# A gated recurrence's pair scores: both half groups of a level placed in one run on TensorE

## The chip, the cores and the metric

The kernel runs on one core of one Trainium2 chip. The metric is the device time of one execution in microseconds (us); three executions of the kernel before give a median of 2510.89 us. A measurement of this kernel can tell about 0.2% (5 us) from no change.

## What is computed

The kernel is a two-layer diffusion trunk: an mLSTM and an RWKV branch in layer 0, a gated recurrence (HGRN) and a long convolution (Hyena) in layer 1. The change lies in the gated recurrence alone. Cut to that, the reference is:

```python
def hgrn_chunk_scan(inputs, S):            # 4 heads, 2 directions, head width 128
    def step(S, blk):
        qc, vc, kc, gc = blk
        b = jnp.cumsum(gc, axis=2)
        o = jnp.einsum('bhtd,bhde->bhte', qc * jnp.exp(b), S)
        pair = jnp.exp(jnp.where(mask, b[:, :, :, None] - b[:, :, None], -jnp.inf))
        A = jnp.einsum('bhtd,bhtsd,bhsd->bhts', qc, pair, kc)
        o = o + jnp.einsum('bhts,bhse->bhte', A, vc)
        b_end = b[:, :, -1]
        S = jnp.exp(b_end)[..., None] * S + jnp.einsum('bhsd,bhse->bhde', kc * jnp.exp(b_end[:, :, None] - b), vc)
        return S, o
```

The sequence has 256 context tokens and 1024 latent tokens. The matrix A, the pair scores of a chunk, is what the moved instructions make.

## The kernel before, in words

`stage_hgrn` (L2663) works in chunks of 128 tokens: 2 context and 8 latent chunks, 10 in all (`SLOTS`). A unit is one head and one direction; there are 8 (`U`). The stage is one long list of slots, 90 in all: in slot `s`, TensorE does chunk `i = s % 10` of the scan of unit `u = s // 10 - 1` and, at the same time, prepares the pair scores of the next unit, `w = u + 1`.

The pair scores of a unit are made in levels 0 to 7. At level n below 7, two tokens of a chunk are paired whose positions first differ in bit n, so a level needs only small blocks of the 128 by 128 score matrix: blocks of 32 by 32 up to level 5, 64 by 64 at level 6, and 32 by 32 for the diagonal (level 7). One level covers 8 latent chunks in two half groups of 4 chunks. `scores(w, n, g)` makes the half group g of level n (L2863) in one of three PSUM banks, taken in turn. In this text S0 and S1 are the half groups 0 and 1. A unit has its levels in its slots 1 to 8; slots 0 and 9 of a unit have none. So there are 64 slots with an S0 and an S1: 8 in each of the 8 units `w`.

VectorE makes the operands of a level: `gaps` (L3055, L3056) and `scale` (L3075, L3076), with ScalarE's exponential (L2966) between them. It also takes the scores out of PSUM by a masked copy, `merge` (L3089), once for each half group, and does the recurrence's `finish_chunk`: the state (L3102) and the output y (L3110 or L3112). Its order in a slot is gaps, finish_chunk of the slot before, merge of S0, scale, merge of S1.

TensorE's order in a slot is written out by hand in the loop at the end of `_(pe)`. Its parts are T, the transpose of the decayed keys (L2885); S0; O, the outputs' two products (L2894, L2895), which wait for the y of the slot before; S1; and U, the update of the state (L2908). Between these stand filling products: projections of coming heads (L2834, and L2825 for v), which depend on nothing in the slot. `part(1)` to `part(4)` issue each about a quarter of a slot's filling products. What the scores wait for is this:

```python
                    if g == 0 and n < L:
                        pe.wait_ge(sig["scaled"], (L + 2) * w + n + 1)
                    if m >= RING:
                        pe.wait_ge(sig["merged"], m - RING + 1)
```

Here `m` counts half groups over all units, two for a level, and `RING` is 3. S1 waits only for a free bank, that is for the merge of the S0 one level earlier; VectorE does that merge ahead of the `scale` for which S0 of the same level has already waited.

Of the kernel before, what the change touches and what calls it, by code (L numbers as in the profile page):

```python
# [504 lines left out]
def scan_order(direction, chunks, ctx_chunks):  # L505

    if direction == 0:
        return list(range(chunks))
    return list(range(ctx_chunks))[::-1] + list(range(ctx_chunks, chunks))[::-1]
# [2153 lines left out]
def stage_hgrn(p, arena, hT, w_dram, mix, shared):  # L2663
# [57 lines left out]
    ends_in = lambda f: min(s for s in due if due[s] >= fills[f][3])  # L2721
    column_of = dict(pieces)
    slot_of = {name: n for n, (name, _) in enumerate(pieces)}
    in_order = [(name, head) for name, head in first_of if name != "turn"]

# [11 lines left out]
    def blocks(n, d):  # L2737


        size = max(32, 1 << n) if n < L else 32  # L2740
        if n == L or 2 << n <= size:
            return [(at, at, size) for at in range(0, C, size)]
        return [(at + d * size, at + (1 - d) * size, size) for at in range(0, C, 2 * size)]
# [6 lines left out]
    with ExitStack() as local:  # L2750
# [17 lines left out]
        with nc.Block() as block:  # L2768
# [34 lines left out]
            @block.tensor  # L2803
            def _(pe):
                done = [0]

                def fill():
                    for f, (name, head, part, _) in enumerate(fills):
                        if f >= BANKS:
                            pe.wait_ge(sig["fill_copied"], f - BANKS + 1)  # L2810
                        bank = p.psum[:, FILL + f % BANKS, :]
                        if name == "turn":
                            pe.wait_ge(sig["normed"], head + 1)
                            for t in range(4):
                                last = nc.tensor.transpose(bank[:, t * P:(t + 1) * P], y[:, head % 2, 4 * part + t, :], p.const("ident"))
                            last.then_inc(sig["fill_ready"], 1)
                            yield
                            continue
                        w = weight[:, slot_of[name]]
                        if f == first_of[name, head]:  # L2820
                            pe.wait_ge(weight_loaded[slot_of[name]], 16 * (head + 1))
                        if name == "v":
                            for t in range(*part):
                                for kk in range(KT):
                                    last = nc.tensor.matmul(bank[:, (t - part[0]) * P:(t - part[0] + 1) * P], hT[:, kk, t * P:(t + 1) * P],  # L2825
                                                            w[:, kk, :], start=(kk == 0), stop=(kk == KT - 1))
                                    if t == part[1] - 1 and kk == KT - 1:
                                        last.then_inc(sig["fill_ready"], 1)
                                    if kk % 4 == 3:
                                        yield  # L2830
                        else:
                            first, width = part[:2]
                            for kk in range(KT):
                                last = nc.tensor.matmul(bank[:, 0:width], w[:, kk, :], hT[:, kk, first:first + width],  # L2834
                                                        start=(kk == 0), stop=(kk == KT - 1))
                                if kk == KT - 1:
                                    last.then_inc(sig["fill_ready"], 1)
                                if width == 512 or kk % 2:
                                    yield

                filling = fill()

                def fill_to(passes_due):
                    while done[0] < passes_due:
                        next(filling)
                        done[0] += 1

                def scores(w, n, g):
                    h, d = units[w]
                    m = group(w, n, g)  # L2850
                    if g == 0 and n < L:
                        pe.wait_ge(sig["scaled"], (L + 2) * w + n + 1)
                    elif g == 0:
                        pe.wait_ge(sig["k_ready"], w + 1)
                        pe.wait_ge(sig["fill_copied"], last_of["q", h])
                    if m >= RING:
                        pe.wait_ge(sig["merged"], m - RING + 1)
                    left = level(w, n) if n < L else k[:, w % 2, CTX:TOK]
                    right = level(w, n) if n < L else q[:, h % 2, :]
                    for c in range(4 * g, 4 * g + 4):  # L2860
                        for key, query, size in blocks(n, d):
                            at = (c - 4 * g) * C + query
                            last = nc.tensor.matmul(p.psum[key:key + size, SCORES + m % RING, at:at + size],  # L2863
                                                    left[:, c * C + key:c * C + key + size], right[:, c * C + query:c * C + query + size],
                                                    start=True, stop=True)
                    last.then_inc(sig["scores_ready"], 1)

                fill_to(due[LEAD])
                for s in range(LAST):
                    u, i = s // SLOTS - 1, s % SLOTS  # L2870
                    w = u + 1
                    part = lambda n: fill_to(due[s - 1] + (due[s] - due[s - 1]) * n // 4)
                    scan, levels = u >= 0, w < U and 1 <= i <= L + 1
                    if scan:
                        h, d = units[u]
                        c = scan_order(d, TILES, CTX_TILES)[i]
                        if i == 0:
                            pe.wait_ge(sig["scaled"], (L + 2) * (u + 1))
                            pe.wait_ge(sig["merged"], 2 * (L + 1) * (u + 1))
                            pe.wait_ge(sig["fill_copied"], last_of["v", h])  # L2880
                    part(1)
                    if scan and i < SLOTS - 1:
                        if s > SLOTS:
                            pe.wait_ge(sig["keys_copied"], (SLOTS - 1) * u + i)
                        nc.tensor.transpose(keys_bank, k_decayed(u)[:, c * C:(c + 1) * C], p.const("ident")).then_inc(sig["keys_turned"], 1)  # L2885
                    if levels:
                        scores(w, i - 1, 0)
                    part(2)
                    if scan and c >= CTX_TILES:
                        lat, number = c - CTX_TILES, G_LAT_CHUNKS * u + i - CTX_TILES  # L2890
                        if number:
                            pe.wait_ge(sig["y_copied"], number)
                        pe.wait_ge(sig["state_ready"], (SLOTS - 1) * u + i)
                        nc.tensor.matmul(out_bank, pairs[:, u % 2, lat, :], v[:, h % 2, c, :], start=True, stop=False)  # L2894
                        nc.tensor.matmul(out_bank, q_decayed(u)[:, lat * C:(lat + 1) * C], state[:, u % 2, :],  # L2895
                                         start=False, stop=True).then_inc(sig["outputs_ready"], 1)
                    part(3)
                    if levels:
                        scores(w, i - 1, 1)
                    part(4)  # L2900
                    if scan and i < SLOTS - 1:
                        number = (SLOTS - 1) * u + i
                        pe.wait_ge(sig["keys_copied"], number + 1)
                        if number:
                            pe.wait_ge(sig["state_ready"], number)
                        if G_LAT_CHUNKS * u + max(i - CTX_TILES, 0):
                            pe.wait_ge(sig["y_copied"], G_LAT_CHUNKS * u + max(i - CTX_TILES, 0))
                        nc.tensor.matmul(update_bank, keys[:, i % 2, :], v[:, h % 2, c, :], start=True, stop=True).then_inc(sig["update_ready"], 1)  # L2908
                fill_to(due[LAST])
# [974 lines left out]
```

## Time and profile before

| | us |
|---|---|
| median of three runs | 2510.89 (2508.03 to 2512.29) |
| the profiled execution, its own time | 2508.68 |
| its span in the trace | 2506.9 |
| first scores of the gated recurrence (L2863) | 1922.6 |
| last scores of the gated recurrence (L2863) | 2333.9 |

Times in the trace count from the start of the span. TensorE's two kinds of record are PE (matmul) and PEld (weight load). A fp32 product of the program shows as two matmul records and two weight loads, so the 16 blocks of a half group at a level below 5 are 32 records. Records of matmuls are pipelined and overlap, so their lengths say less than the distance between the starts of two neighbours; the prediction reads those distances.

### The profile page before, as it was taken

To read this page: it belongs to the slowest core of one execution; us is meant where nothing else is said; L and a number is where in the kernel's file an instruction comes from. 1 tells how busy PE (TensorE), PEld (TensorE's weight loads), DVE (VectorE), ACT (ScalarE), POOL (GpSimd) and SP (SyncE) were. 2 spreads that over 40 slices of the span, in tenths; PEclk is the share of its full clock that TensorE was granted. 3 is DMA by queue.
4 is the path that set the end of the run, shared out by engine and by line. 5 is a ranking of instruction groups with operands and counts; after the bars stand their busy time and mean duration, and the time that the engine had idled before them with its cause. 6 is when DMAs were issued, how large, how long until landed. Compare 5 with 4: busy or idle time off the path is not lost. (4 is left out here: it accounts for less than half of the span.)

```text
span 2506.9 us, 51784 instructions
## 1 busy us (share of the span) xinstructions
PE 2346.6 (94%) x22580; PEld 1443.4 (58%) x22580; DVE 1409.5 (56%) x2260; ACT 812.3 (32%) x1533; POOL 250.0 (10%) x284
## 2 busy tenths in 40 slices
PE   6999999999899978999998998999999999999698
PEld 4444456666544447888884443444884675756443
DVE  3320445553367757777774444654685777788414
ACT  4211222225355644444442222101102445354301
POOL 0000000000011221111221103331100000000100
PEclk8999999999989989999999998999999999999899
DMA  8100122222156554333316322110231100000313
GB/s 325 59 19 7 53 66 74 74 66 65 48 143 180 143 141 120 95 92 92 92 36 219 128 83 66 55 55 17 101 126 48 29 27 27 21 15 10 143 61 115
DMA packets 132206, 209.21 MB, mean 83 GB/s; under 512 B 15709, under 2 KB 95197, under 8 KB 128398
## 3 DMA queue, kind: packets, MB, share of 16 engines
q1 hardware_dynamic: 118574, 156.07, 20.1%
q0 software_dynamic: 13408, 49.84, 6.9%
q8 instruction: 179, 2.93, 0.5%
q14 instruction: 45, 0.37, 0.1%
HBM read 155.34 MB, written 50.53 MB: 82 GB/s over the span
## 5 line engine op out<-in xcount | busy, mean ns | idle before, releaser
L736 PE MATMUL psum<-arena,shared 128*128 128x512 f32 (+1 forms) x864 | 328.9, 525 | 1.5 <-PEq L223 1.5
L2834 PE MATMUL psum<-arena,second_shared 128*128 128x512 f32 (+1 forms) x640 | 292.0, 573 | 10.8 <-PEq L3610 6.4
L736 PEld LDWEIGHTS psum<-arena,shared 128*128 128x128 f32 x864 | 157.0, 191 | 109.0 <-issue 102.0
L1238 PE MATMUL psum<-shared,arena 128*128 128x512 f32 x320 | 149.6, 616 | 0.0
L2236 PE MATMUL psum<-shared,fin_mix 128*128 128x512 f32 x320 | 143.4, 601 | 3.0 <-POOL fin_mix L2369 3.0
L2834 PEld LDWEIGHTS psum<-arena,second_shared 128*128 128x128 f32 x640 | 108.5, 193 | 59.5 <-issue 52.2
L3089 DVE COPY_PREDICATED g_pairs<-g_masks,psum 128x512 f32<-128x512 uint8 x128 | 93.5, 730 | 38.4 <-PE psum L2863 37.8
L1891 ACT COPY r_half<-psum 128x512 f32<-128x512 f32 x100 | 58.6, 586 | 150.2 <-PE psum L1820 150.1
L2236 PEld LDWEIGHTS psum<-shared,fin_mix 128*128 128x128 f32 x320 | 59.8, 192 | 75.0 <-issue 71.5
L1238 PEld LDWEIGHTS psum<-shared,arena 128*128 128x128 f32 x320 | 60.2, 196 | 73.3 <-issue 72.8
L2044 DVE COPY_PREDICATED r_inv<-shared,psum 128x512 f32<-128x512 uint32 x100 | 73.5, 735 | 45.0 <-PE psum L1829 43.9
L840 ACT ACTIVATE shared<-psum 128x512 f32<-128x512 f32 (+1 forms) x48 | 25.2, 524 | 216.3 <-PE psum L736 216.3
L2039 DVE STREAM_TRANSPOSE r_lower<-r_inv 64x256 f32<-64x256 f32 x200 | 87.9, 440 | 2.7
L1820 PE MATMUL psum<-r_inv,r_strict_t 64*64 64x64 f32 x3200 | 75.4, 227 | 13.7 <-issue 8.4
L330 PE MATMUL psum<-arena,shared 128*128 128x512 f32 (+3 forms) x240 | 87.4, 523 | 0.0
L1976 POOL TENSOR_TENSOR r_inv<-r_prod,shared 64x256 f32<-64x256 f32 x80 | 58.0, 725 | 290.3 <-PE psum L1785 185.8
L2825 PE MATMUL psum<-second_shared,arena 128*128 128x128 f32 x640 | 85.2, 280 | 0.0
L1829 PE MATMUL psum<-r_half,r_lower 64*64 64x64 f32 x3200 | 75.1, 226 | 7.8 <-issue 5.9
L2966 ACT ACTIVATE arena<-arena 128x1024 f32<-128x1024 f32 x64 | 69.3, 1083 | 33.6 <-DVE arena L3056 32.0
L2825 PEld LDWEIGHTS psum<-second_shared,arena 128*128 128x128 f32 x640 | 76.4, 192 | 2.0 <-issue 0.5
L1820 PEld LDWEIGHTS psum<-r_inv,r_strict_t 64*64 64x64 f32 x3200 | 60.1, 136 | 27.4 <-issue 13.9
L2863 PEld LDWEIGHTS psum<-arena 128*32 128x32 f32 (+1 forms) x2944 | 42.1, 114 | 56.1 <-issue 37.4
(443 smaller groups left out, 4354.1 us busy)
## 6 DMA issues: line engine op xcount, KB each, us to landing
arena<-scratch_operands SPq DMA_DIRECT2D x152, 128.0 KB, 2.6
shared<-in_l_w_in SPq DMA_DIRECT2D x22, 512.0 KB, 3.9
scratch_spill<-shared POOLq DMA_DIRECT2D x16, 640.0 KB, 3.2
second_shared<-in_l_w_in SPq DMA_DIRECT2D x20, 512.0 KB, 3.9
scratch_operands<-arena POOLq DMA_DIRECT2D x14, 640.0 KB, 8.3
scratch_operands<-arena POOLq DMA_DIRECT2D x28, 320.0 KB, 11.3
shared<-in_l_mod_w SPq DMA_DIRECT2D x8, 1024.0 KB, 9.6
t_matrix<-in_transform SPq DMA_DIRECT2D x8, 1024.0 KB, 4.8
```

The costliest lines, as they stand in the source:

```text
L330: last = nc.tensor.matmul(p.psum[0:rows_out, bank_of[u], 0:width], lhsT, rhs, start=(k == 0), stop=(k == KT - 1))
L736: last = nc.tensor.matmul(p.psum[:, FILL + f % BANKS, 0:width], weight[:, q % PIECES, k, :], hT[:, k, at:at + width], start=(k == 0), stop ...
L1238: last = nc.tensor.matmul(p.psum[:, PROJECT + u % 2, :], hT[:, k, t * P:(t + 1) * P], weight[:, job, k, :], start=(k == 0), stop=(k == KT ...
L1820: last = nc.tensor.matmul(pair_bank(q, lane, jj)[part(r)], strict_t[part(q), b % 2, lane, 2 * jj + r, :], own_inverse(b, lane, 2 * jj + r, ...
L1829: last = nc.tensor.matmul(pair_bank(q ^ r, lane, jj)[part(q)], lower[part(r), q ^ r, four(lane, jj), :], half[part(r), q, four(lane, jj), ...
L2039: last = nc.vector.transpose(lower[part(1 - q), 1], here[part(q), 1])
L2044: nc.vector.copy_predicated(inv[:, b % 2].rearrange("p s l j n -> p s (l j) n"), added_to_pairs(direction(b), n), pair_banks.rearrange("p ...
L2236: last = nc.tensor.matmul(p.psum[:, OUT + 2 * (t % 2) + n, :], mixed[:, t % SLOTS, k, :], weight[:, k, n * BANK:(n + 1) * BANK], start=(k ...
L2825: last = nc.tensor.matmul(bank[:, (t - part[0]) * P:(t - part[0] + 1) * P], hT[:, kk, t * P:(t + 1) * P], w[:, kk, :], start=(kk == 0), st ...
L2834: last = nc.tensor.matmul(bank[:, 0:width], w[:, kk, :], hT[:, kk, first:first + width], start=(kk == 0), stop=(kk == KT - 1))
L2966: nc.scalar.activation(out, out, ACT.Exp).then_inc(sig["exps_ready"], 1)
L3089: nc.vector.copy_predicated(pairs[:, w % 2, 4 * g:4 * g + 4, :], mask(units[w][1], n), chunked(p.psum[:, SCORES + m % RING, :])).then_inc( ...
```

## The change

In the loop of TensorE, `scores(w, i - 1, 1)` (S1) moves from behind `part(3)` to right behind `scores(w, i - 1, 0)` (S0), and the call `part(3)` goes away: `part(4)`, which issues all that is due by the end of the slot, issues what `part(3)` did. No instruction is added or taken away, and the waits are the same.

```diff
                     if levels:
                         scores(w, i - 1, 0)
+                        scores(w, i - 1, 1)
                     part(2)
                     if scan and c >= CTX_TILES:
...
                         nc.tensor.matmul(out_bank, q_decayed(u)[:, lat * C:(lat + 1) * C], state[:, u % 2, :],
                                          start=False, stop=True).then_inc(sig["outputs_ready"], 1)
-                    part(3)
-                    if levels:
-                        scores(w, i - 1, 1)
                     part(4)
```

On TensorE, in slot 2 of the second unit, the order before is as follows. L2885 is T, L2863 the scores, L2834 filling products, L2894 and L2895 are O, and L2908 is U. The listing counts a product once where the trace has two records.

```order
L2885 MATMUL psum<-consts,arena 128x128
L2863 MATMUL psum<-arena 32x32 x16
L2834 MATMUL psum<-arena,second_shared 128x512
L2894 MATMUL psum<-g_v,g_pairs 128x128
L2895 MATMUL psum<-g_state,arena 128x128
L2834 MATMUL psum<-arena,second_shared 128x512
L2863 MATMUL psum<-arena 32x32 x16
L2834 MATMUL psum<-arena,second_shared 128x512
L2908 MATMUL psum<-g_v,g_keys 128x128
```

The same slot after the change follows; the lines of O and U have moved to L2895, L2896 and L2906.

```order
L2885 MATMUL psum<-consts,arena 128x128
L2863 MATMUL psum<-arena 32x32 x32
L2834 MATMUL psum<-arena,second_shared 128x512
L2895 MATMUL psum<-g_v,g_pairs 128x128
L2896 MATMUL psum<-g_state,arena 128x128
L2834 MATMUL psum<-arena,second_shared 128x512 x2
L2906 MATMUL psum<-g_v,g_keys 128x128
```

The two runs of 16 blocks have become one of 32, ahead of O, and the filling products that stood on both sides of the second run are now neighbours.

In the last unit with scores, where there are few filling products, a slot on TensorE before is this.

```order
L2885 MATMUL psum<-consts,arena 128x128
L2863 MATMUL psum<-arena 32x32 x16
L2834 MATMUL psum<-arena,second_shared 128x512
L2894 MATMUL psum<-g_v,g_pairs 128x128
L2895 MATMUL psum<-g_state,arena 128x128
L2863 MATMUL psum<-arena 32x32 x16
L2834 MATMUL psum<-arena,second_shared 128x512
L2908 MATMUL psum<-g_v,g_keys 128x128
```

After the change a slot there is this.

```order
L2885 MATMUL psum<-consts,arena 128x128
L2863 MATMUL psum<-arena 32x32 x32
L2834 MATMUL psum<-arena,second_shared 128x512
L2895 MATMUL psum<-g_v,g_pairs 128x128
L2896 MATMUL psum<-g_state,arena 128x128
L2834 MATMUL psum<-arena,second_shared 128x512
L2906 MATMUL psum<-g_v,g_keys 128x128
```

There too the second run now stands ahead of O. The order of the instructions on VectorE, ScalarE, GpSimd and the DMA queues is the same before and after, in the whole program.

## Rows read from the trace of the kernel before

**Rows 1.** Busy time by stretch: the first unit's levels, a middle unit, the last.

```profile
core 0: us, PE busy (x) PEld busy (x) DVE busy (x) ACT busy (x) POOL busy (x), PEclk, DMA share, GB/s
1923.00:1960.00 37.00, 37.00 (x572) 26.23 (x565) 31.82 (x46) 17.16 (x17) 0.00 (x0) 1.00 0.06 17
2081.00:2138.00 57.00, 56.62 (x595) 30.65 (x594) 43.70 (x71) 27.99 (x37) 0.00 (x0) 1.00 0.07 20
2299.00:2334.00 35.00, 28.21 (x508) 17.27 (x508) 33.26 (x60) 12.13 (x19) 2.23 (x3) 0.95 0.05 17
```

**Rows 2.** Timeline of PE, one slot of a middle unit: start us, length us, instructions.

```profile
2099.44 1.02 PE L2834 MATMUL psum<-arena,second_shared 128*128 128x512 f32 x2
2100.30 0.27 PE L2885 MATMUL psum<-consts,arena 128*128 128x128 f32 x1
2100.50 0.46 PE L2863 MATMUL psum<-arena 128*32 128x32 f32 x32
2100.89 1.12 PE L2834 MATMUL psum<-arena,second_shared 128*128 128x512 f32 x2
2101.85 0.38 PE L2894 MATMUL psum<-g_v,g_pairs 128*128 128x128 f32 x2
2102.07 0.39 PE L2895 MATMUL psum<-g_state,arena 128*128 128x128 f32 x2
2102.30 1.02 PE L2834 MATMUL psum<-arena,second_shared 128*128 128x512 f32 x2
2103.25 0.46 PE L2863 MATMUL psum<-arena 128*32 128x32 f32 x32
2103.64 1.98 PE L2834 MATMUL psum<-arena,second_shared 128*128 128x512 f32 x4
2105.46 0.38 PE L2908 MATMUL psum<-g_v,g_keys 128*128 128x128 f32 x2
...
2106.54 0.27 PE L2885 MATMUL psum<-consts,arena 128*128 128x128 f32 x1
```

**Rows 3.** Timeline of PE, a run of the 64-wide blocks of level 6.

```profile
2007.40 0.68 PE L2863 MATMUL psum<-arena 128*64 128x64 f32 x8
2008.01 1.12 PE L2834 MATMUL psum<-arena,second_shared 128*128 128x512 f32 x2
```

**Rows 4.** Timeline of PE in the first unit's levels.

```profile
1922.99 1.98 PE L2834 MATMUL psum<-arena,second_shared 128*128 128x512 f32 x4
1924.90 0.46 PE L2863 MATMUL psum<-arena 128*32 128x32 f32 x32
1925.29 1.98 PE L2834 MATMUL psum<-arena,second_shared 128*128 128x512 f32 x4
```

**Rows 5.** Timeline of PE in the RWKV stage: runs of 64-wide blocks back to back.

```profile
1055.89 0.69 PE L1820 MATMUL psum<-r_inv,r_strict_t 64*64 64x64 f32 x32
1056.41 0.63 PE L1718 MATMUL psum<-arena 64*64 64x64 f32 x16
1056.87 0.63 PE L1776 MATMUL psum<-r_state,arena 64*64 64x64 f32 x16
```

**Rows 6.** Timeline of PE in the RWKV stage, behind a stall that no engine released.

```profile
984.38 0.62 PE L1820 MATMUL psum<-r_inv,r_strict_t 64*64 64x64 f32 x25 [0.49 <-issue]
984.79 1.14 PE L1767 MATMUL psum<-r_uv,r_prod 64*64 64x64 f32 x32
```

**Rows 7.** Timeline of VectorE in the last unit with scores: the starts of two slots.

```profile
2310.22 0.68 DVE L3055 TENSOR_TENSOR arena<-g_decay 128x512 f32<-128x512 f32 x1
...
2314.46 0.67 DVE L3055 TENSOR_TENSOR arena<-g_decay 128x512 f32<-128x512 f32 x1
```

**Rows 8.** Waits from 1960 to 2296 us: us in total, times, longest us.

```profile
DVE g_pairs L3089 <- PE psum L2863: 35.0, 61, 1.0
...
PEld psum L2894 <- DVE g_y L3110: 5.6, 6, 2.3
...
PE psum L2894 <- DVE g_y L3110: 1.5, 1, 1.5
PEld psum L2894 <- DVE g_y L3112: 1.1, 2, 0.9
```

**Rows 9.** Timeline of VectorE at a unit's end: the last update, then the scan of the logarithms.

```profile
2073.24 0.35 DVE L3102 SCALAR_TENSOR_TENSOR g_state<-g_state,g_ends,psum 128x128 f32<-128x128 f32 x1 [1.36 <-PE psum L2908]
...
2073.71 2.82 DVE L3039 TENSOR_TENSOR_SCAN g_decay<-g_carry_on,second_shared 128x1280 f32<-128x1280 f32 x1
```

## Prediction

> **What bounds the kernel now.** I read the busy time by stretch first, to see which engine ends the time where the moved instructions stand. In the first unit's levels and in a middle unit TensorE is busy 37.00 of 37.00 and 56.62 of 57.00 us, at a granted clock of 1.00; VectorE has 31.82 and 43.70 us [rows 1]. Only in the last unit with scores it turns: VectorE 33.26 of 35.00 us, TensorE 28.21. So the units w = 0 to 6 (56 of the 64 slots with scores) are bound by the stream of TensorE, and w = 7 (8 slots) by VectorE.
>
> A busy TensorE can still hold time that does no work, and busy time doesn't show it, since records overlap. So I next read the timeline of TensorE as distances between starts. A pair of 512-wide records with no scores beside it takes 2100.30 - 2099.44 = 0.86 us, 0.43 each [rows 2]. The two behind S0 take 0.96 until O, 0.10 more. The two ahead of S1 take 0.95, 0.09 more. S1 holds the stream 0.39 (2103.25 to 2103.64), and the four behind it take 1.82 where 4 x 0.43 = 1.72, again 0.10 more. Each run of scores thus costs a join on either side: no filling product streams while scores start, and the first one behind them starts late. As one number: from the end of O to U there are six 512-wide records and S1 in 2105.46 - 2102.30 = 3.16 us; six alone are 2.58. **S1 costs 0.58 us** where it stands. The first unit repeats it: four records and a run in 2.30 us (1922.99 to 1925.29), 0.58 above 1.72 [rows 4].
>
> **The change, part by part.** *The joins.* S1 now follows S0, and the products on its two sides become neighbours; 0.09 + 0.10 = 0.19 us go, in every slot.
>
> *S1 behind S0.* What S1 adds to a run that is already going has no row here, so it is bounded. It can't be more than its 0.39 alone, if the second run waits for the first to end. From below: a level 6 run has 8 records behind each other, 64 wide, and takes 0.61 (2007.40 to 2008.01) [rows 3]; the 32 narrow ones are spread over four places of the array, also 8 behind each other, and take 0.39; so 32 columns in 8 steps are worth 0.22 us, and S1 can't add less than that. Between these the RWKV stage is nearest: there runs of 64-wide blocks stand back to back, and one takes 0.46 (1056.41 to 1056.87) or 0.52 (1055.89 to 1056.41) [rows 5], 0.15 or 0.09 less than 0.61 alone. With the mean of these, 0.12, off its 0.39, S1 adds 0.27. I take that, since it is the only row of runs that follow one another. The saving in a slot is 0.58 - 0.27 = **0.31 us**, with ends 0.58 - 0.22 = 0.36 and 0.58 - 0.39 = 0.19.
>
> The Trainium skill speaks against this: its page "TensorE: Matmul & The Clock Gate", section "Wait — 56ns, not 53.3ns?", says that two matmuls never start closer than about 25 ns. By an estimate from that figure the 32 records of S1 would add 0.80 us to the run, more than they cost now, and the sum would come out 56 x 0.22 = 12 us above the kernel before. The trace differs: 32 records in 0.39 us are 12 ns each [rows 2], so the floor doesn't hold across blocks at different places of the array, and the measurement decides.
>
> *The wait of S1* is no new one. It asks for the merge of the S0 one level earlier, which VectorE does ahead of the scale that S0 waited for. S0 itself stands where it stood.
>
> *O stands later behind S0* by S1's 0.27 us. O waits for the y of the slot before; between 1960 and 2296 us this wait shows nine times, 8.2 us in all [rows 8]. Later by 0.27 it covers some of it. But there VectorE had ended the slot, and what TensorE gains in the slots ahead is partly waited away at the next such place. I count no gain for nine slots and let the cover be.
>
> *VectorE* gets S1 earlier. It now waits 35.0 us in 61 waits for scores [rows 8]; that was no loss while TensorE bound, and is none back. Is it the next bound? In the last unit, where VectorE runs with hardly a gap, a slot takes it 2314.46 - 2310.22 = 4.24 us [rows 7]; the slot of TensorE above takes 2106.54 - 2100.30 = 6.24. A cut of 0.31 stays far from it.
>
> *Between units* there is a chain from VectorE's scan of the logarithms through ScalarE to the first scores of the next unit. It hangs on the last update U: VectorE waits 1.36 us for it and scans right behind [rows 9]. U comes as much earlier as TensorE has saved, so the chain moves with it and the saving is kept.
>
> *The last unit*: S1 falls into waits of TensorE for VectorE. I count 0.
>
> **Sum.** 56 slots less nine is 47; 47 x 0.31 = 14.6 us. The profiled execution's own time is 2508.68 (span 2506.9), so 2494.1. The median of the runs shown is 2.2 us above that execution, from which it would be 2496.3. I say **2495**.
>
> **The rivals.**
>
> *A. The second half of the run is paced by its supply.* Now 32 pairs of load and matmul come at once behind long records, in whose shadow they can be made ready; 64 pairs may be more than is kept ready. The price of a pair that comes fresh: behind a stall of 0.49 us with no releaser, 25 pairs of the RWKV stage took 984.79 - 984.38 = 0.41 us, 16.4 ns each [rows 6]. Then S1 adds 32 x 16.4 = 0.52 us, the slot saves 0.06, and 56 slots 3.4 us: 2505, within 0.2%. Against it: the pace in that row is about that of the array itself, since the 64-wide runs never stalled take 16 ns a pair too [rows 5]. The Trainium skill bears on this in "TensorE: Matmul & The Clock Gate", section "Architectural detail: the array is 16× 32×32, not 1× 128×128", which gives TensorE a queue of 64 instructions; S0 alone fills that exactly, and no row here shows the depth. Chance 0.12.
>
> *B. Slower: the run breaks off.* The same stall of 0.49 us [rows 6] falls into the double run, because instructions are used up at once faster than they arrive. It decides from 0.31 us a slot on. At 0.49 in every slot, 56 x (0.49 - 0.31) = 10 us slower: 2519. For it: the RWKV stage, where small blocks follow without pause, shows such stalls again and again. Against it: the middle unit has 595 matmuls in 57 us [rows 1], some 10 a us, and the double run is only a short burst among long records. Chance 0.06.
>
> *C. No gain reaches the end.* VectorE and ScalarE end more slots than their waits show, or the array empties between S0 and S1 and the joins stay. Then 2508.7, at most 2511. Against it: TensorE's 56.62 of 57.00 us [rows 1]. Chance 0.07. That the change doesn't do what it says is part of this: it would need S1 to wait for its bank, which the order on VectorE excludes.
>
> **How the numbers follow.** My forecast has 0.75. Its own range goes from 56 x 0.36 = 20 us saved (2488.6) to 47 x 0.19 = 9 us (2499.8). About 0.2% (5 us) is what a measurement of this kernel can tell. Faster by more: 0.76, the forecast and a little of A. Within: 0.17, the rest of A and most of C. Slower: 0.07, B and a little of C. The range for 8 in 10 takes the forecast and A, 2489 to 2507; B, C and a gain above the bound stay out.
>
> **What would show it.** In the profile after: runs of L2863 with 64 records (16 at level 6), half as many as before, of 0.66 us between their start and the next filling product's (0.39 + 0.27; from 0.61 to 0.78 by the bounds, 0.91 by A); a middle slot like the one above 0.3 us shorter; VectorE's waits for scores well under 35.0 us; waits of O for y not above 10 us in the same stretch; the last unit as long as now. What would make the prediction wrong is waits marked "issue" within or behind the runs, a granted clock under 1.00 from 1923 to 2290 us, or waits of O that take up the 15 us.

## Result and the profile after

| | kernel before, us | after the change, us | ratio (95% interval) |
|---|---|---|---|
| median | 2509.46 (2505.89 to 2512.29, 4 runs) | 2486.17 (2485.48 to 2493.57, 4 runs) | 0.9917 (0.9896 to 0.9937) |
| profiled execution | 2508.68, span 2506.9 | 2493.57, span 2491.8 | |
| timed again, on another occasion | 2507.68 (2501.33 to 2512.76, 23 runs) | 2491.28 (2488.41 to 2494.07, 6 runs) | 0.9939 (0.9922 to 0.9957) |

The change makes the kernel faster, by 23 us in the first comparison and by 16 us in the second, which has more runs. The direction and the mechanism were forecast. The median of the first comparison lies 3 us below the low end of the range; how far that can be explained is told further down.

**Where the time went.** The trace gives the first and the last start of each line's instructions. With them the span can be cut into stages. L2834 opens the stage of the gated recurrence and L2589 the one behind it; the RWKV stage, which the change doesn't touch, goes from the first start of L1718 to the first start of L2236. Lines by source of the kernel before (the columns are records, shortest, median and longest duration in ns, first and last start in us):

```profile
L1718 PE MATMUL psum<-arena x640: 212/218/366, 919.9 to 1291.2; 64*64 64x64 f32 x160
L2236 PE MATMUL psum<-shared,fin_mix x320: 592/592/1061, 1342.3 to 1521.4; 128*128 128x512 f32 x160
L2834 PE MATMUL psum<-arena,second_shared x640: 379/592/1222, 1885.2 to 2362.1; 128*128 128x512 f32 x128, 128*128 128x256 f32 x32
L2589 PE MATMUL psum<-second_shared,arena x128: 592/592/1192, 2382.3 to 2439.3; 128*128 128x512 f32 x128
```

The same lines of the changed kernel:

```profile
L1718 PE MATMUL psum<-arena x640: 218/218/366, 921.0 to 1292.9; 64*64 64x64 f32 x160
L2236 PE MATMUL psum<-shared,fin_mix x320: 592/592/1057, 1344.4 to 1523.4; 128*128 128x512 f32 x160
L2834 PE MATMUL psum<-arena,second_shared x640: 379/592/1222, 1886.7 to 2347.5; 128*128 128x512 f32 x128, 128*128 128x256 f32 x32
L2589 PE MATMUL psum<-second_shared,arena x128: 592/592/1192, 2367.8 to 2424.2; 128*128 128x512 f32 x128
```

The stage of the gated recurrence went from 2382.3 - 1885.2 = 497.1 to 2367.8 - 1886.7 = 481.1 us, 16.0 shorter. The RWKV stage took 422.4 and 423.4 us. So the whole difference of the two spans, 15.1 us, lies in the changed stage, and a microsecond is lost elsewhere.

**One slot.** The slot that [rows 2] shows before, on TensorE after the change:

```profile
2093.97 0.27 PE L2885 MATMUL psum<-consts,arena 128*128 128x128 f32 x1
2094.18 0.76 PE L2863 MATMUL psum<-arena 128*32 128x32 f32 x64
2094.87 1.13 PE L2834 MATMUL psum<-arena,second_shared 128*128 128x512 f32 x2
2095.83 0.38 PE L2895 MATMUL psum<-g_v,g_pairs 128*128 128x128 f32 x2
2096.05 0.39 PE L2896 MATMUL psum<-g_state,arena 128*128 128x128 f32 x2
2096.28 2.74 PE L2834 MATMUL psum<-arena,second_shared 128*128 128x512 f32 x6
2098.85 0.39 PE L2906 MATMUL psum<-g_v,g_keys 128*128 128x128 f32 x2
2099.07 1.02 PE L2834 MATMUL psum<-arena,second_shared 128*128 128x512 f32 x2
2099.93 0.27 PE L2885 MATMUL psum<-consts,arena 128*128 128x128 f32 x1
```

From T to T it is 2099.93 - 2093.97 = 5.96 us where it was 6.24: 0.28 less. The run of 64 records holds the stream 2094.87 - 2094.18 = 0.69 us, so S1 adds 0.30 to the 0.39 of S0. The six filling records between O and U take 2098.85 - 2096.28 = 2.57 us, within a hundredth of 6 x 0.43 = 2.58: the two joins are gone. In level 6 [rows 3] the doubled run takes 1.07 us, 0.46 on top of 0.61:

```profile
2001.84 1.15 PE L2863 MATMUL psum<-arena 128*64 128x64 f32 x16
2002.91 1.13 PE L2834 MATMUL psum<-arena,second_shared 128*128 128x512 f32 x2
```

**All slots.** I measure a unit from the start of its first run of scores to that of the next unit's first; the chain between units is then part of it. In us:

| kernel | w=0 | 1 | 2 | 3 | 4 | 5 | 6 | sum | less than before |
|---|---|---|---|---|---|---|---|---|---|
| before | 46.57 | 56.62 | 57.29 | 57.45 | 57.17 | 52.76 | 51.43 | 379.29 | |
| after | 44.23 | 54.31 | 54.99 | 55.08 | 54.85 | 50.76 | 49.14 | 363.36 | 15.93 |

Each unit gains between 2.00 and 2.37 us. 15.93 / 56 = **0.284 us a slot**, the same as in the slot above. In other executions of the same two kernels the units come out within 0.05 us of these.

Cut finer, from the start of each S0 to that of the next in the same unit, there are 49 distances in the seven units. In 46 of them the gain hangs on the level alone: 0.28 us at levels 0 to 4 (0.30 once), 0.32 at level 5, whose runs have half as many records, and 0.34 at level 6. The other three follow one another in w=5, with 0.53, 0.08 and -0.09 us, and hold the one place at which O stops TensorE for more than 0.3 us. The distance from the last S0 of a unit to the next unit's first gains 0.24 to 0.28. Another pair of traces, of the same two kernels, gives the 49 values again to 0.01 us.

**Busy time and waits.** The middle and the last stretch of [rows 1], after the change:

```profile
core 0: us, PE busy (x) PEld busy (x) DVE busy (x) ACT busy (x) POOL busy (x), PEclk, DMA share, GB/s
2075.00:2132.00 57.00, 56.62 (x602) 32.23 (x601) 43.80 (x73) 30.09 (x41) 0.00 (x0) 1.00 0.08 23
2286.00:2320.00 34.00, 28.00 (x509) 17.27 (x510) 33.06 (x59) 10.82 (x16) 0.78 (x2) 0.90 0.03 11
```

TensorE's busy share in the middle unit is what it was, 56.62 of 57.00: a reader who looked only there would see no change. The stream was full before and is full now; it carries less that is not work. The waits that answer to [rows 8], from 1960 to 2290 us:

```profile
DVE g_pairs L3087 <- PE psum L2863: 20.6, 29, 1.0
PEld psum L2895 <- DVE g_y L3108: 5.6, 5, 2.7
...
PE psum L2895 <- DVE g_y L3108: 1.8, 1, 1.8
PEld psum L2895 <- DVE g_y L3110: 1.1, 2, 0.9
```

VectorE's waits for scores fell from 35.0 us in 61 to 20.6 in 29. O's waits for y add up to 8.5 us where they were 8.2. These sums need care: most are waits of PEld, the weight loads, and a load can wait while the matmuls of earlier products still run. One of those before, with the matmuls (PE) of the same place:

```profile
2067.94 1.12 PE L2834 MATMUL psum<-arena,second_shared 128*128 128x512 f32 x2
2069.11 0.49 PE L2894 MATMUL psum<-g_v,g_pairs 128*128 128x128 f32 x2
2069.11 0.30 PEld L2894 LDWEIGHTS psum<-g_v,g_pairs 128*128 128x128 f32 x2 [0.87 <-DVE g_y L3112]
```

The load waits 0.87 us, but O starts 2069.11 - 2067.94 = 1.17 us behind the first of the two products that follow S0, where it was 0.96 in [rows 2]: the matmuls lose 0.21.

### The profile page after: what moved, and what is told of

The parts are those of the page before. It is cut to its first block and busy times, and to the rows that moved or that the text cites. A ratio compares the mean times of both kernels' runs of the same rounds, so it can differ in the third digit from the quotient of the medians.

```text
span 2491.8 us, 51784 instructions
## 1 busy us (share of the span) xinstructions
PE 2327.2 (93%) x22580; PEld 1441.3 (58%) x22580; DVE 1405.3 (56%) x2260; ACT 812.6 (33%) x1533; POOL 250.4 (10%) x284
## 5 line engine op out<-in xcount | busy, mean ns | idle before, releaser
L2834 PE MATMUL psum<-arena,second_shared 128*128 128x512 f32 (+1 forms) x640 | 281.8, 566 | 11.1 <-PEq L3608 6.4
L2834 PEld LDWEIGHTS psum<-arena,second_shared 128*128 128x128 f32 x640 | 111.9, 194 | 76.1 <-issue 70.8
L2236 PE MATMUL psum<-shared,fin_mix 128*128 128x512 f32 x320 | 143.4, 601 | 3.0 <-POOL fin_mix L2369 3.0
L2236 PEld LDWEIGHTS psum<-shared,fin_mix 128*128 128x128 f32 x320 | 59.8, 192 | 75.0 <-issue 71.5
L3358 PE MATMUL psum<-arena,yf_weight 128*128 128x512 f32 x168 | 74.4, 592 | 0.0
```

The costliest lines, as they stand in the source:

```text
L2236: last = nc.tensor.matmul(p.psum[:, OUT + 2 * (t % 2) + n, :], mixed[:, t % SLOTS, k, :], weight[:, k, n * BANK:(n + 1) * BANK], start=(k ...
L3358: last = nc.tensor.matmul(bank(made), left[:, k, :], right[:, k, :], start=(k == 0), stop=(k == HALF - 1))
```

## Experiments

Each kernel ran with the kernel before on the same chip. Ratios are to that. The stage is again from the first start of L2834 to that of L2589, in the profiled execution; before it is 497.1, after the change 481.1.

### The same two kernels again

The changed kernel was timed again, and the kernel before against itself.

> The changed kernel again, timed beside the kernel before on one chip. If the gain is what the trace of the stage shows (481.1 against 497.1 us from the first filling product to the output stage), it is 16 us, a ratio of 0.9936. If the medians of the first comparison are right, it is 23 us, a ratio of 0.991, and the trace of this run must show some 7 us less outside or inside the stage than the first one.

> The kernel before against itself, with a profile of its own. Ratio 1.000 within 0.001. Its profile tells how far one execution's time and its stage boundaries move with nothing changed: if two profiles of it differ by 5 to 8 us outside the gated recurrence, the gap between 16 and 23 us is in that spread; if they agree within 2 us, it is not.

Measured: the changed kernel 2491.28 us, ratio 0.9939 (0.9922 to 0.9957), stage 481.5; the kernel before 2508.92 (2500.69 to 2512.7, 12 runs) against 2507.68, ratio 1.0002 (0.999 to 1.0014), stage 497.3. The gain is 16.4 us here, as much as the stage gives. The two profiled executions of the kernel before differ by 3.7 us in span (2506.9 and 2510.6). The second one's RWKV stage:

```profile
L1718 PE MATMUL psum<-arena x640: 213/218/363, 919.8 to 1296.8; 64*64 64x64 f32 x160
L2236 PE MATMUL psum<-shared,fin_mix x320: 592/592/1150, 1346.7 to 1525.8; 128*128 128x512 f32 x160
```

It took 426.9 us where it had taken 422.4. In the changed kernel it was 423.4 and then:

```profile
L1718 PE MATMUL psum<-arena x640: 213/218/363, 920.8 to 1287.5; 64*64 64x64 f32 x160
L2236 PE MATMUL psum<-shared,fin_mix x320: 592/592/1061, 1340.3 to 1519.4; 128*128 128x512 f32 x160
```

419.5 us. So an execution of one and the same kernel differs from the next by some 4 us in a stage that nobody touched, while the changed stage repeats to 0.4. Outside the changed stage the two traces of the kernel before take 2009.8 and 2013.3 us: 3.5 apart, which lies between the two values that the expectation had set. The runs below widen this: over all eleven traces the time outside that stage is 2003.0 to 2013.3 us.

### Joined everywhere but in the last unit

```diff
                         scores(w, i - 1, 0)
+                        if w < U - 1:
+                            scores(w, i - 1, 1)
...
-                    part(3)
-                    if levels:
-                        scores(w, i - 1, 1)
+                    if w == U - 1:
+                        part(3)
+                        if levels:
+                            scores(w, i - 1, 1)
```

> S0 and S1 in one run in the units 0 to 6, the order before in the last unit with scores. By the stream of TensorE, 56 slots at 0.285 us: 16 us faster than before, as fast as the full change within 0.6 us. If the last unit holds the part of the gain that the prediction left out, this is some 7 us slower than the full change.

Measured: 2491.42 us (2489.8 to 2498.69, 6 runs), ratio 0.9947 (0.9929 to 0.9965); stage 483.0. The units w = 0 to 6 are those of the change to 0.05 us. The time is that of the change, and so are the units that were joined: the gain is made in them. The stage is 1.5 to 1.9 us longer than with the joined run in the last unit too (481.5, 481.1), which the total doesn't show. What the last unit does is taken up again below.

### Both ahead of O, but in two runs

S1 stands ahead of O as in the change, but part 2 of the filling products lies between it and S0.

```diff
                         scores(w, i - 1, 0)
                     part(2)
+                    if levels:
+                        scores(w, i - 1, 1)
                     if scan and c >= CTX_TILES:
...
-                    part(3)
-                    if levels:
-                        scores(w, i - 1, 1)
                     part(4)
```

> S1 ahead of O, but with the filling products of part(2) between S0 and S1, so that there are again two runs of scores in a slot. If the gain is that of one run instead of two, nothing is left: within 3 us of the kernel before. If it is that S1 comes earlier for VectorE, or that O stands later behind S0, most of it stays: over 10 us faster.

Measured: 2503.5 us (2500.2 to 2509.03, 12 runs), ratio 0.9986 (0.9974 to 0.9997); stage 495.3, units 376.9 in sum. A slot of it on TensorE (T is L2885, O L2896 and L2897, U L2907):

```profile
2097.14 0.27 PE L2885 MATMUL psum<-consts,arena 128*128 128x128 f32 x1
2097.34 0.46 PE L2863 MATMUL psum<-arena 128*32 128x32 f32 x32
2097.73 1.12 PE L2834 MATMUL psum<-arena,second_shared 128*128 128x512 f32 x2
2098.78 0.46 PE L2863 MATMUL psum<-arena 128*32 128x32 f32 x32
2099.17 0.49 PE L2896 MATMUL psum<-g_v,g_pairs 128*128 128x128 f32 x2
2099.50 0.39 PE L2897 MATMUL psum<-g_state,arena 128*128 128x128 f32 x2
2099.72 2.74 PE L2834 MATMUL psum<-arena,second_shared 128*128 128x512 f32 x6
2102.30 0.38 PE L2907 MATMUL psum<-g_v,g_keys 128*128 128x128 f32 x2
```

From T to U it is 5.16 us, to the hundredth what [rows 2] give (2105.46 - 2100.30). A second run thus costs the same ahead of O as behind it, and of the 49 distances between S0 and S0, 46 are those of the kernel before to 0.01 us. VectorE does get S1 earlier (its waits for scores fall from 35.0 to 25.3 us), but that alone gains nothing: what the change gains is that S1 has no run of its own. By the median the kernel is 4.2 us faster, a little more than the 3 us of the first expectation. The 1.8 us of the stage lie mostly in one unit (w = 5: 52.76 before, 51.34 here): O stands later behind S0 and waits less for y, 2.1 us in two waits against 8.2 in nine [rows 8].

### One run, but behind O

```diff
-                    if levels:
-                        scores(w, i - 1, 0)
                     part(2)
...
                     part(3)
                     if levels:
+                        scores(w, i - 1, 0)
                         scores(w, i - 1, 1)
```

> One run of S0 and S1 as in the change, but behind O and part(3), where S1 stood before. If one run instead of two is what counts, the stage is some 14 us shorter than before, 483 us (the 16 us of the change less the 1.9 us that S1 ahead of O gave in the run with the two apart). If the gain needs scores early in the slot for VectorE, less than half of it is left, over 489 us.

Measured: 2531.96 us (2525.53 to 2535.39, 4 runs), ratio 1.0102 (1.007 to 1.0133): 26 us slower; stage 525.7. The units: 43.79, 58.83, 59.06, 61.59, 57.31, 59.92, 57.90. The first one, which has no O, is 2.78 us shorter than before, 2.3 of it as in the change and 0.4 from a wait for the scaled arena that is gone; every other is as long as before or longer. The second expectation, a stage over 489 us, holds by far. Waits from 1960 to 2300 us (O is L2892 here):

```profile
DVE g_pairs L3088 <- PE psum L2863: 89.6, 46, 2.3
PEld psum L2892 <- DVE g_y L3109: 32.0, 18, 3.1
PE psum L2892 <- DVE g_y L3109: 17.8, 15, 2.3
PE psum L2892 <- DVE g_y L3111: 10.2, 12, 1.5
```

And a piece of TensorE's timeline:

```profile
2091.88 0.49 PE L2892 MATMUL psum<-g_v,g_pairs 128*128 128x128 f32 x2 [1.36 <-DVE g_y L3109]
...
2093.38 0.76 PE L2863 MATMUL psum<-arena 128*32 128x32 f32 x64
```

The run is as short as in the change (64 records, 2093.38 to 2094.07), but VectorE waits 89.6 us for it. VectorE has its work in the kernel's order: until it has merged the scores it doesn't come to the y that the next O asks for, and O stops TensorE by 1.36 us in this slot. The join saves 0.28 a slot, and in a slot like this the wait takes back several times that.

### Three runs

S1 is cut into two halves of 16 records with a filling product between. `scores` gets the chunks of a piece as one more argument; that part of the edit is left out here.

```diff
-                        scores(w, i - 1, 1)
+                        scores(w, i - 1, 1, (0, 2))
+                    fill_to(min(done[0] + 1, due[s]))
+                    if levels:
+                        scores(w, i - 1, 1, (2, 4))
```

> The kernel before with S1 cut into two pieces of two chunks, with one more filling pass between them: three runs of scores in a slot. By the price of a run, two joins of 0.19 us in all and 0.09 us of start, 56 slots are 0.28 x 56 = 16 us slower, the stage 513 us. If the price lies in the number of blocks and not in the runs, the stage stays at 497 us within 2.

Measured: 2535.71 us (2535.19 to 2537.7, 4 runs), ratio 1.0122 (1.0089 to 1.0156); stage 525.3. TensorE, with the two pieces of S1 (scores are L2865 here):

```profile
2092.42 0.33 PE L2865 MATMUL psum<-arena 128*32 128x32 f32 x16
2092.68 1.13 PE L2834 MATMUL psum<-arena,second_shared 128*128 128x512 f32 x2
2093.74 0.33 PE L2865 MATMUL psum<-arena 128*32 128x32 f32 x16
```

A run of 16 takes 0.26 us (2092.42 to 2092.68). Two of these in place of one of 32 are 2 x 0.26 - 0.39 = 0.13 more, and with two joins, 0.19, a third run should cost 0.32 a slot; the 0.28 of the expectation left out that a half run takes more than half the time. Of the 49 distances from S0 to S0, 45 grow by 0.32 to 0.34 us. The other four, and the ends of some units, hold changed waits of O and U for y, and with these the seven units are 21.7 us longer, 0.39 a slot. The stage grew by 28.2, where the expectation said 16. The rest is in the last unit, 39.02 us from its first run to its last where it was 31.76: there the second half of S1 comes a product later, and VectorE, which ends that unit, waits 6.3 us for scores in eight waits where it had none. So this kernel pays the price of a run a second time, and adds delays that aren't part of it.

### Three runs, the additional one earlier

To have the third run without the delay, S0 is cut instead, and its first half goes ahead of the last product of part 1.

```diff
-                    part(1)
+                    if levels:
+                        fill_to(max(done[0], due[s - 1] + (due[s] - due[s - 1]) // 4 - 1))
+                    else:
+                        part(1)
...
-                        scores(w, i - 1, 0)
+                        scores(w, i - 1, 0, (0, 2))
+                        part(1)
+                        scores(w, i - 1, 0, (2, 4))
```

> Three runs of scores in a slot as in the run with S1 cut in two, but it is S0 that is cut, and its first piece is moved a filling pass forward, so that neither half group ends later in the order than before. If the price of a third run is 0.33 us wherever it stands, the units 0 to 6 are 18 us longer than before and the last unit about as long as before: stage 513 to 517 us. If the price lies in S1 coming late, the stage is within 3 us of 497.

Measured: 2536.76 us (2535.01 to 2537.14, 4 runs), ratio 1.0109 (1.009 to 1.0129); stage 521.4, units 401.47 in sum. That is 4 us above the expected stage at the least. The units are 22.2 us longer than before, and a part of that is one wait:

```profile
PE psum L2865 <- DVE arena L3084: 8.5, 6, 2.3
```

S0 now comes earlier and waits 8.5 us for the scaled arena at the starts of units; before it was 3.3 in six waits. Without these 5.2 us the third run costs (22.2 - 5.2) / 56 = 0.30 us a slot. From S0 to S0, where that wait plays no part, 46 of the 49 distances grow by 0.30 to 0.35 us. The price of a run is so found in three kernels: 0.28 us by taking away a run of 32 records, 0.33 by cutting one into two, late or early in the slot. The stage is 24.3 us longer. Of the 2.1 us outside the seven units, 1.1 stand behind a wait for a DMA after the last scores, in a stretch at a low granted clock that is taken up below.

### The run a part later, O right behind it

Part 2 of the filling products goes ahead of T; the run and then O follow T without a product between.

```diff
-                    part(1)
+                    part(2)
...
                         scores(w, i - 1, 0)
-                    part(2)
+                        scores(w, i - 1, 1)
...
-                    part(3)
-                    if levels:
-                        scores(w, i - 1, 1)
```

> The change, with part(2) moved ahead of the transpose, so that O stands right behind the run of scores. The joins are as many as in the change (O's first load takes the place of a filling product's), so the stage is 481 us within 2. If a join to O is cheaper than one to a filling product, it is shorter by 56 x 0.1 = 6 us; if O now waits for y, longer.

Measured: 2498.85 us (2492.23 to 2502.69, 10 runs), ratio 0.9968 (0.9954 to 0.9982); stage 488.0, units 11.3 us shorter than before where the change has 15.93. The waits of TensorE's matmuls show the difference (O is L2894):

```profile
PE psum L2894 <- DVE g_y L3107: 6.3, 6, 2.2
PE psum L2894 <- DVE g_y L3109: 2.4, 3, 1.1
PE psum L2894 <- DVE g_state L3099: 2.1, 3, 1.4
```

10.8 us in twelve waits of O from 1960 to 2300 us, where the change has 2.3 in two. VectorE waits 30.1 us for scores here, where the change has 20.6: scores that come later by a part delay it, as behind O, only less.

### The run at the head of the slot

Part 1 ahead of T is left out (part 2 issues its products too), so that T and the run open the slot.

```diff
-                    part(1)
...
                         scores(w, i - 1, 0)
+                        scores(w, i - 1, 1)
...
-                    part(3)
-                    if levels:
-                        scores(w, i - 1, 1)
```

> The change, with part(1) no longer ahead of the transpose: transpose and the run of scores open the slot, part(2) stands between them and O. If scores that come later in a slot are paid for in waits of O for y, scores that come earlier take such waits away: the stage 479 to 481 us against 481.3 of the change. If the scores' operands are not ready that early, TensorE waits for L3074's place and the stage is 483 us or more.

Measured: 2490.47 us (2479.39 to 2496.28, 6 runs), ratio 0.992 (0.9897 to 0.9944); stage 481.4, units 363.79 in sum. Nothing tells it from the change (2491.28, 481.5, 363.36). Earlier scores give nothing more here: of O's waits 1.4 us are left on TensorE's matmuls where the change has 2.3, but the run itself then waits 7.6 us for the scaled arena instead of 5.3. No kernel tried here is faster than the change by more than the runs can tell.

## Why the prediction was right, and where it was wrong

**The bound.** Right. Seven units are bound by TensorE's stream, and what leaves the stream leaves the time: 0.28 us in a slot, 0.284 in the mean of 56.

**The joins.** Right: 0.19 us a slot, seen in the 2.57 us of the six records between O and U. The Trainium skill's page "TensorEngine Tiling (Array Packing)", section "Key Properties", says that changing the tiling mode drains TensorE. It gives no price. The trace is in line with it: 0.09 us ahead of a run and 0.10 behind it [rows 2], once per run and not per record. That the joins are this drain, and nothing else about small blocks, was not tried by itself.

**S1 behind S0.** It was put at 0.27 (0.22 to 0.39) from the runs of the RWKV stage; at the levels with 32 records it is 0.30, so that these slots gain 0.58 - 0.30 = 0.28 where the sum had 0.31. The row that stood nearest gave 0.09 and 0.15 for what a run saves behind another. It compared runs of 32 and of 16 records, in blocks of 64 by 64, with 8 records of level 6, so that it came near is in part luck. Here a run saves 0.39 - 0.30 = 0.09 for the narrow blocks, and 0.61 - 0.46 = 0.15 for level 6: taking the mean of the two made the saving 0.03 too large at the narrow levels. The sum also priced all slots alike, where levels 5 and 6 gain 0.32 and 0.34. Over the 47 slots of the sum the price was 47 x (0.31 - 0.284) = 1.2 us too large.

**Rival A and the floor.** A wanted a run of 0.91 us; it is 0.69. The floor weighed there would have made it longer still. 64 records in 0.69 us are 10.8 ns each, well under the 16.4 ns from which A took its price: in this run no such pace shows. **Rival B** wanted a stall in the run. In TensorE's matmuls the waits "issue" from 1923 to 2290 us come to one of 0.6 us at a filling product, and the kernel before has the same one. **Rival C** falls with the unit sums.

**O and the nine slots.** This step failed, in the reading and in the size. I left nine slots out, on the ground that VectorE had ended them and that TensorE's gain would be waited away there. The nine waits of [rows 8] are eight places, since the longest counts in both lists, and at seven of them only the weight load waits. In the matmuls O is late at three of the eight by nothing, at four by 0.2 to 0.3 us, and at one by 1.6 us: 2.5 us in all, not 8.2. So TensorE's stream bound in nearly all nine. After the change O is late by about as much in sum, 2.7 us, though TensorE comes to it earlier, so VectorE's y must come earlier too, and a wait that keeps its length costs nothing of the gain. Only at the longest wait is the gain gone (1.84 us for 1.47), and shortly ahead of it a slot gained 0.53. Nine slots at 0.284 are 2.6 us that the sum put at nothing. 56 slots at 0.284 are 15.9 us, where I had 47 at 0.31, 14.6. Of the two misses one is 2.6 too little and the other 1.2 too much; that they have opposite signs is luck.

**Between units** the gain is kept: it is in the sums of the units, which contain the chain.

**The last unit** was counted as 0, and the stage says 0.1 (16.0 less 15.93). It is not that nothing happened. Ahead of its first runs TensorE waits about 2 us twice, and near the end of the second a stretch begins that runs at the lower of its clocks (1.2 of 2.4 GHz). Before, in pieces of 5 us (PE busy, granted clock, DMA share, GB/s):

```profile
2300.00:2305.00 5.00, 3.11 (x66) 0.68 0.27 102
2305.00:2310.00 5.00, 4.29 (x90) 0.98 0.00 0
```

After the change:

```profile
2284.00:2289.00 5.00, 2.14 (x68) 0.71 0.29 108
2289.00:2294.00 5.00, 5.00 (x75) 0.60 0.00 0
```

Of ten microseconds the lower clock took 5 x (0.32 + 0.02) = 1.7 before, and 5 x (0.29 + 0.40) = 3.45 after. In the kernel that keeps the old order in this unit it took 3.45 as well (granted 0.56 and 0.75 from 2279 to 2289 us), so the place of S1 in this unit is not what makes the stretch longer. From the unit's first run to T behind its last scores it took 35.55 us before, 35.17 after, and 36.00 in that kernel. Against the old order with a like stretch the joined run thus saves 0.8 us, against the kernel before 0.4. But behind this T TensorE waits for a weight's DMA, 3.77 us before and 4.10 after, and there the 0.4 is gone.

The stretch behind that wait holds most of the 1.5 to 1.9 us by which the stage of the kernel with the old order is longer. In 7 us that begin with the end of the wait the granted clock was 0.76 before and after, but 0.54 there, and also 0.54 in the kernel with three runs early: from the first product behind the wait to the second T TensorE took 5.76 us after the change, and 7.04 and 6.89 us in these two. Why the stretch at the lower clock is longer in some kernels stays open.

**The sum and the step that failed.** Against the profiled execution the sum was 2494.1, and the changed kernel's profiled execution took 2493.57. That is close by luck in part: the units gained 15.9 us instead of 14.6, and a microsecond was lost outside the stage. What the range missed is the median of the first comparison, 2486.17, and the terms don't explain that: with their measured sizes the sum is 2508.68 - 15.9 = 2492.8. The step that failed there is the base. "The profiled execution's own time is 2508.68", and the low end, "56 x 0.36 = 20 us saved (2488.6)", takes the bounds of the price off that one execution as if the rest of the kernel always took the same. The prediction gave the rest no term. Over eleven traces it took 2003.0 to 2013.3 us outside the changed stage, and 23 runs of the kernel before spread from 2501.33 to 2512.76 us.

Three of the four runs of the first comparison lie at 2485.5 to 2486.6, below all six of the second. Their spans are 2483.7 to 2484.8 us. With the stage at the 481.1 to 481.5 us of the two traces, 2002 to 2004 us would have to stand outside it, at the short end of what the traces show. By this working the 23 us of the first comparison are the 16 of the change and a short rest of the kernel. These three runs have no trace, so that isn't shown, and which part was short stays open. The RWKV stage is one that varies: over the eleven traces, of kernels that all have it unchanged, it took between 419.2 and 429.1 us. The part ahead of it varies too, from 913.6 to 921.0 us.

## What to carry to other kernels

On a stream that is always busy, look at the distances between starts, not at the busy share: a change from wide products to a run of small blocks and back cost 0.3 us each time here and stood in no column of busy or idle time. Join such runs, but at the place where the engine that uses their result wants them: one run behind O cost 26 us, the same run ahead of it saved 16. A wait of the weight loads is not yet a wait of the matmuls: look at both before a slot is counted as ended by another engine. And a range is made of the bounds of the terms and of how far executions of one kernel differ.

## What the runs showed of the hardware

- Records of 32-wide blocks: 16 take 0.26 us, 32 take 0.39, 64 take 0.69. A run costs about 0.12 us to begin, then about 9 ns a record.
- A run of 64 loads and 64 matmuls showed no break; that it would have none could not be read from runs of 32.
- The granted clock in ten microseconds around the last unit's first runs was 0.83 before (0.68 and 0.98) and 0.66 after (0.71 and 0.60). It was 0.66 too (0.56 and 0.75) in the kernel that has the old order in this unit.
- A weight load of O waited 0.87 us for VectorE while O's matmuls came 0.21 us late: of the 8.2 us of O's waits in [rows 8] the matmuls lost 2.5.
- A stage of many small matmuls differs by 4 us and more between executions of one kernel (422.4 and 426.9; 423.4 and 419.5), and by 10 us over eleven traces (419.2 to 429.1). The waits "issue" of its matmuls, which no engine released, go some way with it: 28.8 to 30.4 us in the four shortest, 34.5 in the longest. What they wait for stays open. The stage of the gated recurrence repeats to 0.4 (497.1 and 497.3; 481.1 and 481.5).
